# Attention inside a hybrid block: heads issued as pairs, four score banks, one output copy for each pair

### What does this kernel compute?

```python
def window_attention_latent(q, k, v, kc, vc, sink):
    ...
    s_loc = jnp.where(valid[None, :, None, None], s_loc, NEG_INF)
    s_ctx = jnp.einsum('bqhgd,bkhd->bhgqk', qb, kc)   # qb is q * D ** -0.5
    p = jax.nn.softmax(jnp.concatenate([s_loc, s_ctx, s_sink], axis=-1), axis=-1)
    o = p_loc @ v_window + p_ctx @ v_ctx
def context_attention(q, k, v, sink):      # layer 0 only
    p = jax.nn.softmax(jnp.concatenate([q @ k, s_sink], axis=-1), axis=-1)
    o = p[..., :-1] @ v
```

### Which lines change?

The scores of two jobs are issued one behind the other, and so are their values, alternating between the halves at each tile of keys. A fourth score bank and buffer and two more buffers of turned probabilities are added. One copy of 128 partitions takes the outputs of both jobs. `norms(p)` now stands behind the turns of the second job of a pair. `late_mod` of layer 0, which reads bank 5, moves from the end of attention into the Hyena stage, since bank 5 is now a score bank.

```diff
         ptmp, at = carve(at, 2, N_TOK)
         assert at <= WORK
 
-        SC_BUFS, SC_BANKS = 3, (0, 1, 6)
+        SC_BUFS, SC_BANKS, PT_BUFS = 4, (0, 1, 6, 5), 4
         sc, at = carve(after_proj, SC_BUFS, N_TOK)
-        pT, at = carve(at, 2, N_TOK)
+        pT, at = carve(at, PT_BUFS, N_TOK)
         rot, at = carve(at, 4, SEQ)
         st, at = carve(at, SC_BUFS, 8)
         sqb, at = carve(at, 2, N_TOK)
@@ -992,16 +992,19 @@
                                            ident)
                     last.then_inc(turn_ready, 1)
 
-                def values(n):
-                    lat, i, half, qt = todo[n]
-                    rows_ = slice(half * HEAD, (half + 1) * HEAD)
+                def values(p):
+                    lat, i, _, qt = todo[2 * p]
                     nk = 4 if lat else 2
-                    pe.wait_ge(turn_read, base + n + 1)
-                    if n >= 2:
-                        pe.wait_ge(pv_read, base + n - 1)
+                    pe.wait_ge(turn_read, base + 2 * p + 2)
+                    if p:
+                        pe.wait_ge(pv_read, base // 2 + p)
                     for kt_ in range(nk):
-                        last = T.matmul(ps[4][rows_, 0:P], abv[:, kt_, 24 + half * HEAD:24 + (half + 1) * HEAD],
-                                        pT[:, n % 2, kt_ * P:(kt_ + 1) * P], start=(kt_ == 0), stop=(kt_ == nk - 1))
+                        for half in range(2):
+                            rows_ = slice(half * HEAD, (half + 1) * HEAD)
+                            last = T.matmul(ps[4][rows_, 0:P],
+                                            abv[:, kt_, 24 + half * HEAD:24 + (half + 1) * HEAD],
+                                            pT[:, (2 * p + half) % PT_BUFS, kt_ * P:(kt_ + 1) * P],
+                                            start=(kt_ == 0), stop=(kt_ == nk - 1))
                     last.then_inc(pv_ready, 1)
 
                 def norms(i):
@@ -1013,15 +1016,19 @@
 
                 scores(0)
                 scores(1)
-                for it in range(len(todo) + 1):
-                    if it + 2 < len(todo):
-                        scores(it + 2)
-                    if it < len(todo):
-                        turns(it)
-                    if it:
-                        values(it - 1)
-                    if it % 2 == 0 and it // 2 < 2 * PAIRS:
-                        norms(it // 2)
+                pairs_ = len(todo) // 2
+                for p in range(pairs_ + 1):
+                    if p + 1 < pairs_:
+                        scores(2 * p + 2)
+                        scores(2 * p + 3)
+                    if p < pairs_:
+                        turns(2 * p)
+                    if p:
+                        values(p - 1)
+                    if p < pairs_:
+                        turns(2 * p + 1)
+                    if p < 2 * PAIRS:
+                        norms(p)
                 link.end_phase()
 
             def gate_sums(layer):
@@ -1760,9 +1767,9 @@
                 def copies(n):
                     nk = 4 if todo[n][0] else 2
                     ac.wait_ge(turn_ready, base + n + 1)
-                    if n >= 2:
-                        ac.wait_ge(pv_ready, base + n - 1)
-                    A.copy(pT[:, n % 2, 0:nk * P], ps[2 + n % 2][:, 0:nk * P]).then_inc(turn_read, 1)
+                    if n >= PT_BUFS:
+                        ac.wait_ge(pv_ready, base // 2 + (n - PT_BUFS) // 2 + 1)
+                    A.copy(pT[:, n % PT_BUFS, 0:nk * P], ps[2 + n % 2][:, 0:nk * P]).then_inc(turn_read, 1)
                     ac.wait_ge(turn_read, base + n + 1)
 
                 def units(i):
@@ -2215,6 +2222,8 @@
                 for b in range(2):
                     ve.wait_ge(hy_turned, hy_no(layer, b))
                     V.tensor_copy(x1t[:, :, hy_cols(lo, b)], pair_of(ps[2 * b + 1], w)).then_inc(x1_copied, 1)
+                if layer == 0:
+                    late_mod()
                 products(0, 0)
                 products(0, 1)
                 for b in range(2):
@@ -2273,12 +2282,11 @@
                         V.tensor_scalar(sc_m[:, 0:keys_m], sc_m[:, 0:keys_m], st_m[:, 5:6], None,
                                         ALU.mult).then_inc(prob_ready, 1)
 
-                def outputs(n):
-                    lat, i, half, qt = todo[n]
-                    rows_ = slice(half * HEAD, (half + 1) * HEAD)
-                    ve.wait_ge(pv_ready, base + n + 1)
+                def outputs(p):
+                    lat, i, _, qt = todo[2 * p]
+                    ve.wait_ge(pv_ready, base // 2 + p + 1)
                     q0 = lat * SEQ + qt * P
-                    V.tensor_copy(hT[rows_, PAIRS + 2 + i, q0:q0 + P], ps[4][rows_, 0:P]).then_inc(pv_read, 1)
+                    V.tensor_copy(hT[:, PAIRS + 2 + i, q0:q0 + P], ps[4][:, 0:P]).then_inc(pv_read, 1)
 
                 link(V.tensor_scalar(rows[:, 24:24 + SW_HEADS], rows[:, 24:24 + SW_HEADS], -1.0, None, ALU.mult))
 
@@ -2290,12 +2298,10 @@
                 for it in range(len(todo) + 3):
                     if it <= len(todo):
                         softmax_step(it)
-                    if it >= 3:
-                        outputs(it - 3)
+                    if it >= 4 and it % 2 == 0:
+                        outputs(it // 2 - 2)
                     if it % 2 == 1 and 3 <= it and (it - 3) // 2 < 2 * PAIRS:
                         to_unit((it - 3) // 2)
-                if layer == 0:
-                    late_mod()
                 link.end_phase()
 
             def gate_inputs(layer):
```

### Where does the old version spend its time?

How to read it: one execution, slowest core, us unless ns; L and a number is a source line. 1 busy time by engine, 2 the same in 40 slices (tenths; PEclk the granted TensorE clock), 3 DMA queues, 4 the chain that set the end, 5 groups by cost and what they waited for, 6 DMA issues and landing times. The chain is left out here.

```text
span 2423.2 us, 37968 instructions
## 1 busy us (share of the span) xinstructions
PE 2211.4 (91%) x15957; PEld 1343.5 (55%) x15958; DVE 817.9 (34%) x1615; ACT 296.8 (12%) x636; POOL 119.3 (5%) x138
## 2 busy tenths in 40 slices
PE   6999889799999999999889889889999878888997
PEld 4445568644444444447578753239983323325997
DVE  2798656413556555343645320110010101001001
ACT  3010431111000000211311120010000000000001
POOL 0000112112000000100122100000000000000000
PEclk9999989999999999999988889999999999999999
DMA  9455000023434343233000179998859999999850
GB/s 359 150 175 155 1 2 4 3 70 109 155 121 173 122 143 128 87 70 114 8 3 3 37 269 405 409 406 356 298 210 393 409 406 409 406 410 406 353 205 19
DMA packets 198908, 482.17 MB, mean 199 GB/s; under 512 B 34369, under 2 KB 87832, under 8 KB 198377
## 3 DMA queue, kind: packets, MB, share of 16 engines
q1 hardware_dynamic: 197737, 477.11, 53.1%
q0 software_dynamic: 1024, 2.89, 0.4%
HBM read 478.88 MB, written 1.05 MB: 198 GB/s over the span
## 5 line engine op out<-in xcount | busy, mean ns | idle before, releaser
L1332 PE MATMUL bank<-hT,ring 128*128 128x512 f32 x704 | 306.6, 597 | 3.4 <-ACT hT L1700 3.4
L1380 PE MATMUL bank<-hT,ring 128*128 128x512 f32 (+1 forms) x704 | 263.6, 535 | 0.0
L1332 PEld LDWEIGHTS bank<-hT,ring 128*128 128x128 f32 x704 | 134.5, 191 | 174.1 <-issue 172.2
L1380 PEld LDWEIGHTS bank<-hT,ring 128*128 128x128 f32 x704 | 133.3, 190 | 127.4 <-issue 122.6
L1475 PE MATMUL bank<-ring,work 128*64 128x512 f32 (+1 forms) x768 | 146.2, 528 | 23.3 <-DMA ring<-in_moe_w_gate 8.7
L2649 DVE TENSOR_TENSOR work<-work,bank 128x512 f32<-128x512 f32 (+1 forms) x24 | 14.9, 621 | 438.0 <-PE bank L1475 438.0
L1342 PE MATMUL bank<-work,ring 128*128 128x512 f32 x352 | 152.7, 592 | 0.0
L1475 PEld LDWEIGHTS bank<-ring,work 128*64 128x64 f32 x768 | 54.9, 140 | 111.4 <-issue 82.8
L1342 PEld LDWEIGHTS bank<-work,ring 128*128 128x128 f32 x352 | 66.9, 190 | 84.2 <-issue 68.6
L1484 PE MATMUL bank<-work,ring 128*128 128x144 f32 x832 | 109.0, 286 | 0.1
L1546 PE MATMUL bank<-ring,work 128*64 128x512 f32 x384 | 89.8, 600 | 18.1 <-DMA ring<-in_moe_w_down 18.1
(11 more groups left out here) (353 smaller groups left out, 2705.7 us busy)
## 6 DMA issues: line engine op xcount, KB each, us to landing
ring<-in_moe_w_down SPq DMA_DIRECT2D x128, 512.0 KB, 14.6
ring<-in_moe_w_gate SPq DMA_DIRECT2D x112, 512.0 KB, 14.3
ring<-in_w_mod SPq DMA_DIRECT2D x96, 512.0 KB, 5.8
ring<-in_moe_w_up SPq DMA_DIRECT2D x96, 512.0 KB, 14.4
work<-in_moe_w_up SPq DMA_DIRECT2D x96, 512.0 KB, 14.7
qz<-in_moe_w_gate SPq DMA_DIRECT2D x80, 512.0 KB, 14.3
work<-in_moe_w_down SPq DMA_DIRECT2D x64, 512.0 KB, 13.8
ring<-in_w_in SPq DMA_DIRECT2D x38, 512.0 KB, 4.8
```

Of the source, the lines that this page charges most:

```text
L1332: last = T.matmul(ps[2 * ft + which][:, lo:N_TOK], wide(sg + which)[:, k, ft * P:(ft + 1) * P], hT[:, k, lo:N_TOK], start=(k == 0), stop=( ...
L1380: last = T.matmul(ps[n % 4][:, t0:N_TOK], wide(s)[:, k, half * P:(half + 1) * P], hT[:, k, t0:N_TOK], start=(k == 0), stop=(k == KT - 1))
```

### How long did it take before?

| what | before |
|---|---|
| time, median of 3 | 2424.7 us (2423.08 to 2425.49) |
| the profiled execution, its span | 2425.2 us, 2423.2 us |
| attention, layer 0: first score to last copy of an output | 263.6 to 325.8 us |
| attention, layer 1: the same | 1174.6 to 1218.0 us |
| TensorE busy, 1185 to 1195 us | 10.00 of 10 us, granted clock 1.00 |
| VectorE, ScalarE busy there | 7.05, 6.99 us |
| TensorE busy, 265 to 275 us | 8.59 us, granted clock 0.65 |
| first six score instructions (three heads) of layer 0, from 263.58 us | 3.78 us together |
| context jobs of layer 0, starts of scores | 318.96 and 320.53 us, 1.57 us apart |
| `late_mod` of layer 0 on VectorE | 325.81 to 326.24 us, the last work of the stretch |
| data moved, 1211 to 1332 us | 3 GB/s |

### What did the forecast say?

TensorE sets the pace in attention, but the new order closes a longer loop through ScalarE: 4.1 us a layer, twice, 8.2 us, less 2.3 and 0.5 us back, is 5.4 us slower: 2430.0 us, range 2426 to 2434.

### What happened to the run time?

Run time went up by 0.71%.

| | before | after |
|---|---|---|
| time, median of 4 | 2424.14 us (2423.08 to 2425.49) | 2441.57 us (2437.00 to 2445.22) |
| ratio | | 1.0071, 95% interval 1.0055 to 1.0087 |
| the profiled execution, its span | 2425.2, 2423.2 us | 2445.2, 2443.2 us |
| attention, layer 0: first score to first work of the delta stage on TensorE | 63.76 us | 69.43 us |
| attention, layer 1: the same | 44.51 us | 52.78 us |

The forecast was 2430.0 us with a range that ended at 2434; the kernel is slower, as forecast, by some three times as much. The two attention stretches took 13.9 us more. The other 6.1 us of the profiled execution stand in stages that both kernels share (`late_mod` apart, which moved into one of them), 2.6 us of them within the first 31 us, before anything that was changed; that execution was also the slowest of its four, 3.65 us above the median.

A forecast was written before the change was run, and what follows sets the result against it.

The forecast's parts named there:

- The loop: Latent pairs in attention: ScalarE waits for the norm product behind the second head's turns; 6.95 us a pair against 6.36.
- The clock: TensorE in the attention stretches: the forecast had no term for a falling clock in its 6.95 us a pair.
- The sum: Both attention stretches: 8.2 us lost, 2.3 us back from layer 0's context heads, 0.5 from `late_mod`; 5.4 us slower.
- the later first norm product: Start of each layer's attention: the first norm product comes one set of turns later, about 1.1 us more per layer.
- The overlap of the halves: TensorE scores and values in attention: score pair 1.6 us, value pair 1.15; TensorE's own work falls to about 5.0 us a pair.
- The context heads and the late modulation: Layer 0 attention: 12 context heads fall from 1.57 to 1.35 or 1.4 us each, 2.3 us back; `late_mod` leaves, 0.5 back.

### Why the direction was right and the size wrong

The main cause of the slowdown is the place of the norm product. The change issues it behind the turns of the pair's second head, and ScalarE, which runs its list in order, stops in front of the unit factor until it comes. With the whole change and the norm product put back behind the turns of the first head the kernel took 2409.06 us, 16 us under the kernel before (2425.45 beside it) and 32 us under the change (2441.57). The direction does not hang on the step that failed, the clock: with the clock held up by filler work on TensorE the kernel was still slower than before, 2432.34 us against 2425.45.

- **The loop, right.** The forecast chained the end of the second head's exponentials, its turns, the norm product, the unit, two exponentials and a copy to 6.95 us a latent pair against 6.36. The trace after shows 7.01 us, and ScalarE's wait went from 1.49 to 2.23 us (forecast: 2.1).
- **The clock, missed.** This is the step that failed: the forecast took every term of the loop at full clock, as if TensorE could stand idle for 2.4 us in every 7 and stay fast. After the change its granted clock was 0.82 or 0.83 in three of four later stretches of 10 us in layer 1; in one pair the first turns took 1.12 us instead of 0.66 and the values 1.97 instead of 1.09, in another the second turns 1.12 and the norm product 1.92 instead of 1.02, all of it ahead of the unit factor for which ScalarE stops, and these pairs took 7.91 and 8.31 us instead of 7.01. With 1.6 us of useless products set into the long gap of each latent pair from the second on, the clock stayed at 1.00 for the next 30 us of layer 1, pairs took 7.0 us, and the kernel took 2432.34 us; in the profiled executions the two attention stretches were 7.3 us shorter than with the change. The Trainium skill, page "TensorE: Matmul & The Clock Gate", Part 1, describes the slow level as the default, which activity releases. The trace of the change agrees: the clock fell in a loop in which TensorE was busy 5.2 to 6.7 of 10 us. One run does not: with only the norm product moved, TensorE was busy 10.00 of 10 us from 326 to 346 us and stayed at a granted 0.50, and here the measurement decides.
- **The sum.** With the clock held up, the two attention stretches came to 114.89 us against 108.27 before: 6.6 us for the loop, the later first norm product and what the context heads give back, where the forecast had 5.4. The first norm product of layer 1 started 7.55 us behind the first score, against 6.09: 1.5 us where 1.1 was forecast. The change as it was measured has 6.6 + 7.3 = 13.9 us there. By the medians it is 17.4 us slower, so of the 12 us beyond the forecast 1.2 are the loop and its start, about 7.3 the clock in attention, and 3.5 are explained by nothing in this sum.
- **The overlap of the halves, undersized.** The forecast let the two instructions of one half stand in each other's way and put the score pair at 1.6 us and the value pair at 1.15. The score pair took 1.06 us, what one head took before, and the value pair 1.03, again what one head took. The table of the kernel before held this already: its first three heads took 3.78 us at a granted clock of 0.50, where one head's scores alone take 2.00 us (read in the kernel with only the norm product moved), so two of the three ran in the time of one. With a pair at three quarters they would have taken 5.0 us, by an estimate from these 2.00. This changed nothing in the time here, since TensorE's gap took it up, and it is why the variant with the early norm product reached 4.95 us a pair. The Trainium skill, page "TensorE: Matmul & The Clock Gate", Part 3, says that matmuls at different tile positions of the array run at the same time; the trace agrees, with four score instructions in the time of two.
- **The context heads and the late modulation, right.** Context jobs started 1.37 us apart (forecast 1.35 to 1.4, before 1.57). `late_mod` now runs in a wait of VectorE for the Hyena products that is still 2.98 us long, and TensorE's wait at the end of the stretch fell from 1.90 to 1.44 us.
- **The rest, not traced to the change.** 6.1 us of the profiled difference lie outside attention, in stages that do the same work in all these kernels. Over the five profiled executions the time outside attention was 2307.5 to 2321.0 us, with the change at the upper end, and 2.6 us of its excess stood in the first 31 us. There the granted clock was 0.82 from 12 to 31 us against 0.91 in the kernel before; with filler work in the gap it was 0.82 too. Behind attention the clock of these stages also differs from run to run: from 60 to 80 us behind the stretch of layer 1 it was 0.67 in the kernel before, 0.72 with the change and 1.00 with only the norm product moved, the execution with the 2307.5 us. What sets the clock there stays open, and with it whether the change has a part in the 6.1 us.

The pairing was not at fault. Putting only the norm product late, with scores and values unpaired as before, took 2453.04 us (2442.12 to 2459.68); with the pairs, banks and single output copy added it is 2441.57, about 11 us less.

### What carries over to other kernels?

When work on the busiest engine is cut, chain the loop that is left through the engines that run in order: a product that another engine's next step waits for belongs in front of work whose result is needed later. Here one product's place in the list decided between 16 us won and 17 us lost. Price the gap that a new wait opens on TensorE twice, once as time and once as clock, since a slow turn or product inside the loop lengthens the loop again.

### What did the runs show of the hardware beyond the forecast?

- With gaps of 2.4 and 0.4 us in a loop of 7 us, TensorE's granted clock fell in some pairs and not in others. With the longer gap cut to 0.9 us by filler work it stayed at 1.00 from 1186.5 to 1216.5 us, the second to the fifth pair, and was 0.85 over the last 9 us of the stretch, where a gap of 1.96 us stands. What sets it off was not isolated.
- Once fallen, the clock can stay down under full work: with the norm product alone moved, TensorE was busy 10.00 of 10 us in both stretches from 326 to 346 us at a granted 0.50, and a context job took 2.81 us instead of 1.57.
- f32 products of two halves, each product two instructions, overlapped fully, although they were issued in twos for the same half: eight score instructions at half clock took 3.78 us, as six had before.
